# Score tiles in single-head jobs, and small matmul groups spread over more slots, in a hybrid decoder trunk

## The edit

Each score job becomes one head of one pair: sixteen jobs a layer of 256 columns instead of eight of 512. Inside a job the matmuls of one head run together, where the two heads alternated before. VectorE evicts each job by itself. The score tiles are placed at other points of the step list (tile 0 earlier, tile 3 later), `chunk_b`, the second retention product and `inverse_yt` of level 16 get slots of their own, the two halves of the retention product change places, and some jobs get other banks.

```diff
-    s += [("copy", "rq0"), ("copy", "rq1"), ("bonus",), ("rotate", "rq0"),
-          ("copy", "rk0"), ("rotate", "rq1"), ("scores", 0), ("scores", 1), ("copy", "rk1"), ("rotate", "rk0"), ("to_rows", "v"), ("scores", 2),
-          ("scores", 3), ("wide", 0, 0), ("wide", 0, 1), ("rotate", "rk1"), ("wide", 0, 2), ("wide", 0, 3),
+    s += [("copy", "rq0"), ("copy", "rq1"), ("bonus",), ("rotate", "rq0"), ("scores", 0),
+          ("copy", "rk0"), ("rotate", "rq1"), ("scores", 1), ("copy", "rk1"), ("rotate", "rk0"), ("to_rows", "v"), ("scores", 2),
+          ("wide", 0, 0), ("wide", 0, 1), ("rotate", "rk1"), ("scores", 3), ("wide", 0, 2), ("wide", 0, 3),
...
+    after[4] += [("retain_values", 1), ("retain_out", 1)]
     after[5] += [("ret_low",)]
-    for i, step in [(INV0, ("inverse_x", 16)), (INV0, ("chunk_b",)), (INV0, ("retain_values", 1)), (INV0, ("retain_out", 1)),
-                    (INV0 + 1, ("inverse_y", 16)), (INV0 + 1, ("inverse_yt", 16)),
+    for i, step in [(3, ("chunk_b",)), (INV0, ("inverse_x", 16)), (INV0 + 1, ("inverse_y", 16)), (INV0 + 2, ("inverse_yt", 16)),
...
-                any6(f"rows_{step[1]}{p}", 1, (2, 3) if step[1] == "v" else (4, 5, 6, 7))
+                any6(f"rows_{step[1]}{p}", 1, (2, 3, 4, 5, 6, 7) if step[1] == "v" else (4, 5, 6, 7))
         elif kind == "scores":
-            for hh in range(2):
-                any6(f"scores{step[1]}{hh}", 1, (2, 3, 4, 5, 6, 7) if step[1] < 2 else (4, 5, 6, 7))
+            for p in range(2):
+                for hh in range(2):
+                    any6(f"scores{step[1]}{p}{hh}", 1, (2, 3, 4, 5, 6, 7) if step[1] < 3 else (4, 5, 6, 7))
...
-            layer += [(f"yt{step[1]}_0", 7, 1), (f"yt{step[1]}_1", 2, 1)]
+            layer += [(f"yt{step[1]}_0", 7, 1), (f"yt{step[1]}_1", 5, 1)]
...
-            layer += [("b0", 7, 1), ("b1", 3, 1)]
+            layer += [("b0", 5, 1), ("b1", 6, 1)]
...
                 def scores(t):                                   # TensorE
-                    banks = [begin(f"scores{t}{hh}", layer) for hh in range(2)]
-                    for p in range(2):
-                        for src, c0 in ((PI, 0), (TA, 128)):
+                    for p in range(2):
+                        for hh in range(2):
+                            job = f"scores{t}{p}{hh}"
+                            b = begin(job, layer)
+                            hr = slice(64 * hh, 64 * hh + 64)
                             for c in (2 * t, 2 * t + 1):
...
-                                to = slice(256 * p + c0, 256 * p + c0 + 128)
-                                for hh in range(2):
-                                    hr = head_rows(hh)
-                                    ins = mm(banks[hh][head_rows(c % 2), to], src[hr, p, cs], AR[hr, :, p, ps_], start=True, stop=True)
+                                o = b[64 * (c % 2):64 * (c % 2) + 64, :]
+                                mm(o[:, 0:128], PI[hr, p, cs], AR[hr, :, p, ps_], start=True, stop=True)
+                                ins = mm(o[:, 128:256], TA[hr, p, cs], AR[hr, :, p, ps_], start=True, stop=True)
+                            end(ins, job, layer)
...
                     yb = begin(f"ret_y{p}", layer)               # the products of the inner scores
+                    for c in range(NT): ...                      # now first, start=c == 0
                     for c in range(1, NT): ...                   # those of the state, now last
-                    for c in range(NT): ...
...
                 def scores(t):                                   # VectorE
-                    for hh in range(2):
-                        tt(SC[:, slot(t, hh):slot(t, hh) + 3:2, :], ps(job, layer)[:, :].rearrange("p (a c) -> p a c", a=2),
-                           const("score_mask").unsqueeze(1).to_broadcast([P, 2, 256]), ALU.mult)
+                    for p in range(2):
+                        for hh in range(2):
+                            tt(SC[:, slot(t, 2 * p + hh), :], ps(job, layer)[:, 0:256], const("score_mask"), ALU.mult)
```

More of the change, by code:

```diff
@@ L582, in blocks_out @@
             def blocks_out(layer):
-                sp.wait_ge(*read("scores31", layer))
+                sp.wait_ge(*read("scores311", layer))
                 for c in range(2):
@@ L913, in scores @@
                                 ps_ = slice(chunk_place(c) * CH, (chunk_place(c) + 1) * CH)
-                                to = slice(256 * p + c0, 256 * p + c0 + 128)
-                                for hh in range(2):
-                                    hr = head_rows(hh)
-                                    ins = mm(banks[hh][head_rows(c % 2), to], src[hr, p, cs], AR[hr, :, p, ps_], start=True, stop=True)
-                                    if (p, c0, c) == (1, 128, 2 * t + 1):
-                                        end(ins, f"scores{t}{hh}", layer)
+                                o = b[64 * (c % 2):64 * (c % 2) + 64, :]
+                                mm(o[:, 0:128], PI[hr, p, cs], AR[hr, :, p, ps_], start=True, stop=True)
+                                ins = mm(o[:, 128:256], TA[hr, p, cs], AR[hr, :, p, ps_], start=True, stop=True)
+                            end(ins, job, layer)
                 def inverse_x(n):
@@ L1136, in retain_values @@
                     yb = begin(f"ret_y{p}", layer)
+                    for c in range(NT):
+                        ts = slice(c * P, (c + 1) * P)
+                        for hh in range(2):
+                            h, hr = 2 * p + hh, slice(64 * hh, 64 * hh + 64)
+                            mm(yb[hr, ts], rows["rv"][:, c, h * N:(h + 1) * N], RSB[:, hh, ts], start=c == 0, stop=False, skip_group_check=True)
                     for c in range(1, NT):
@@ L1140, in retain_values @@
                             hr = slice(64 * hh, 64 * hh + 64)
-                            mm(yb[hr, ts], RST[hr, p, c - 1, :], RQ[hr, p, ts], start=c == 1, stop=False, skip_group_check=True)
-                    for c in range(NT):
-                        ts = slice(c * P, (c + 1) * P)
-                        for hh in range(2):
-                            h, hr = 2 * p + hh, slice(64 * hh, 64 * hh + 64)
-                            ins = mm(yb[hr, ts], rows["rv"][:, c, h * N:(h + 1) * N], RSB[:, hh, ts], start=False, stop=c == NT - 1, skip_group_check=True)
+                            ins = mm(yb[hr, ts], RST[hr, p, c - 1, :], RQ[hr, p, ts], start=False, stop=c == NT - 1, skip_group_check=True)
                     end(ins, f"ret_y{p}", layer)
@@ L1354, in copy @@
                     if job in ("mq0", "mk0"):
-                        act.wait_ge(*full("scores31", layer))
+                        act.wait_ge(*full("scores311", layer))
                     dst = {"mq": MQ, "mk": MK}.get(job[:2], RRAW)[:, p, :]
@@ L1705, in scores @@
                 def scores(t):
-                    for hh in range(2):
-                        job = f"scores{t}{hh}"
-                        dve.wait_ge(*full(job, layer))
-                        tt(SC[:, slot(t, hh):slot(t, hh) + 3:2, :], ps(job, layer)[:, :].rearrange("p (a c) -> p a c", a=2),
-                           const("score_mask").unsqueeze(1).to_broadcast([P, 2, 256]), ALU.mult).then_inc(done(job, layer), 1)
+                    for p in range(2):
+                        for hh in range(2):
+                            job = f"scores{t}{p}{hh}"
+                            dve.wait_ge(*full(job, layer))
+                            tt(SC[:, slot(t, 2 * p + hh), :], ps(job, layer)[:, 0:256], const("score_mask"), ALU.mult).then_inc(done(job, layer), 1)
                 def mask(level):
```

## The computation

```python
def hybrid_layer(x, ...):
    h = rmsnorm(x, norm_w)
    p_rwkv, p_conv, p_moba, p_ret = split(h @ w_in)
    y_rwkv = rwkv7_time_mix(...) * silu(gate)
    ...
    y_ret = retention_chunkwise(q, k, v) * silu(gate)
    return x + concatenate([y_rwkv, y_conv, y_moba, y_ret]) @ w_out

def step(state, inp):               # rwkv7, one position, per head of 64
    r_t, w_t, k_t, v_t, kk_t, a_t = inp
    s_kk = einsum('bhij,bhj->bhi', state, kk_t)
    state = state * w_t - s_kk * (kk_t * a_t) + v_t * k_t
    y_t = einsum('bhij,bhj->bhi', state, r_t)

def step(R, inp):                   # retention, one chunk of 128
    inner = einsum('bhnd,bhmd->bhnm', qc, kc) * decay_intra
    y = einsum('bhnm,bhmd->bhnd', inner, vc) + einsum('bhnd,bhde->bhne', qc * q_decay, R)
```

## The kernel as it stood

| what | before |
|---|---|
| time, median of 3 runs | 588.39 us (588.18 to 588.77) |
| time of the profiled execution | 588.39 us |
| span of the profiled execution | 586.6 us |
| TensorE matmul busy | 578.5 us (99%) |
| TensorE weight load busy | 469.3 us (80%) |
| VectorE busy | 369.5 us (63%) |
| ScalarE busy | 275.2 us (47%) |
| GpSimd busy | 251.4 us (43%) |
| mean granted TensorE clock | 0.998 |

### Its profile

How to read it: one execution, slowest core, us unless ns; L and a number is a source line. 1 busy time by engine, 2 the same in 40 slices (tenths; PEclk the granted TensorE clock), 3 DMA queues, 4 the chain that set the end, 5 groups by cost and what they waited for, 6 DMA issues and landing times.

```text
span 586.6 us, 12056 instructions
## 1 busy us (share of the span) xinstructions
PE 578.5 (99%) x4924; PEld 469.3 (80%) x4924; DVE 369.5 (63%) x620; ACT 275.2 (47%) x547; POOL 251.4 (43%) x197
## 2 busy tenths in 40 slices
PE   9999999999999999999999999999999999999995
PEld 7978888888877777888898788888888677788884
DVE  4999975473168558674444897937414874778173
ACT  6485331354164465433757643223524525735253
POOL 5846451056831313435435555402494313246340
PEclk9999999999999999999999999999999999999999
DMA  9556635065422121354544433423634121224513
GB/s 280 161 163 205 190 76 115 0 146 130 118 63 73 38 73 43 111 176 139 162 126 125 109 100 83 119 33 109 139 96 111 37 74 37 73 72 144 175 40 144
DMA packets 103370, 64.63 MB, mean 110 GB/s; under 512 B 29023, under 2 KB 94227, under 8 KB 103188
## 3 DMA queue, kind: packets, MB, share of 16 engines
q1 hardware_dynamic: 103316, 63.86, 39.2%
HBM read 55.71 MB, written 8.14 MB: 109 GB/s over the span
## 4 chain that ended last, share of the span: by engine, by line
PE 94%; DVE 3%; DMA 2%; issue 0%; SPq 0%; ACT 0%; POOL 0%; ACTq 0%; DVEq 0%; POOLq 0%
PE bank L755 17%; PE bank L758 16%; PE bank L757 15%; PE bank L1177 5%; PE bank L1175 5%; PE bank L1176 5%; PE bank L838 3%; PE bank L839 2%; PE bank L840 2%; PE bank L974 2%; PE bank L1001 2%; PE bank L985 2%; PE bank L717 1%; PE bank L801 1%; PE bank L902 1%; PE bank L802 1%
## 5 line engine op out<-in xcount | busy, mean ns | idle before, releaser
L689 POOL TENSOR_TENSOR w_lo<-w_raw,w_hi 128x512 fp32r<-128x512 f32 x156 | 219.2, 1425 | 294.8 <-ACT w_hi L1249 293.4
L755 PE MATMUL bank<-act_hi,w_hi 128*128 128x512 f32 x432 | 174.3, 404 | 0.0
L758 PE MATMUL bank<-act_lo,w_hi 128*128 128x512 f32 x432 | 168.7, 390 | 0.0
L757 PE MATMUL bank<-act_hi,w_lo 128*128 128x512 f32 x416 | 162.5, 391 | 0.0
L1249 ACT ACTIVATE w_hi<-w_raw 128x512 fp32r<-128x512 f32 x140 | 80.1, 620 | 77.7 <-PE bank L840 28.2
L755 PEld LDWEIGHTS bank<-act_hi,w_hi 128*128 128x128 f32 x432 | 81.1, 188 | 26.2 <-issue 9.4
L758 PEld LDWEIGHTS bank<-act_lo,w_hi 128*128 128x128 f32 x432 | 81.1, 188 | 17.4
L757 PEld LDWEIGHTS bank<-act_hi,w_lo 128*128 128x128 f32 x416 | 78.2, 188 | 14.6
L1175 PE MATMUL bank<-w_hi,act_hi 128*128 128x512 f32 x128 | 50.0, 391 | 0.0
L1177 PE MATMUL bank<-w_hi,act_lo 128*128 128x512 f32 x128 | 49.8, 389 | 0.0
L1176 PE MATMUL bank<-w_lo,act_hi 128*128 128x512 f32 x128 | 49.8, 389 | 0.0
(11 more groups left out here) (205 smaller groups left out, 953.0 us busy)
## 6 DMA issues: line engine op xcount, KB each, us to landing
w_raw<-in_w_in_dram SPq DMA_DIRECT2D x62, 512.0 KB, 4.0
w_raw<-in_w_out_dram SPq DMA_DIRECT2D x16, 512.0 KB, 3.9
pages<-in_x_dram SPq DMA_DIRECT2D x4, 512.0 KB, 6.0
x_or_y<-in_x_dram SPq DMA_DIRECT2D x4, 512.0 KB, 4.2
x_scratch<-x_or_y SPq DMA_DIRECT2D x4, 512.0 KB, 3.8
x_or_y<-x_scratch SPq DMA_DIRECT2D x4, 512.0 KB, 3.7
out_dram<-pages SPq DMA_DIRECT2D x8, 256.0 KB, 2.3
bias_scratch<-pages SPq DMA_DIRECT2D x1, 1280.0 KB, 7.8
```

Of the source, the lines that this page charges most:

```text
L689: ins = pool.tensor_tensor(low, raw, w_hi[:, i % HI, k, 0:n].bitcast(F32), ALU.subtract)
L755: mm(b[:, :], hi, act_hi[:, k, :], start=n == 0, stop=False)
L757: mm(b[:, :], lo, act_hi[:, k, :], start=False, stop=False)
L758: ins = mm(b[:, :], hi, act_lo[:, k, :], start=False, stop=n == KT - 1)
```

## Timing with the edit

Slower: a run takes 0.64% more time than it did.

The kernel takes 592.53 us (median of 5 runs, 591.79 to 592.68) against 588.39 us before: ratio 1.0064, 95% interval 1.0054 to 1.0076. It is slower by 4.1 us, past the end of the predicted range.

The account below looks back on a forecast made before the run. The prediction took TensorE, busy in 99% of the span, as the bound: about 0.6 us for order plus 1.5 us for boundaries less 0.5 us of waiting gave +1.6 us, taken a little lower as 589.8 us, range 587.9 to 592.0.

Parts of the forecast that it names:

- That TensorE bounds the kernel and that the number of groups decides: Whole kernel: TensorE busy in 99% of the span; same matmuls, in another order and in more separate groups.
- The cost of a boundary: Score, inverse, value and retention groups: ten more boundaries at 0.1 to 0.2 us each, an estimated 1.5 us.
- The order inside a score tile: Score jobs: four records in a row share a quarter, 32 ns each instead of 30, about 0.6 us over 256 records.
- The gain of the transfer wait: First inverse product: its 0.22 us wait for a transfer goes in both layers with `chunk_b` ahead, about 0.5 us gained.
- VectorE has room: Block inverse chain: VectorE's idle 1.69, 2.24 and 2.74 us absorb the fourth score tile's 5 us delay; smaller evictions off the path.

## Afterwards

### Why the prediction was right in its direction and wrong in its size

The main cause: the change cuts the small matmuls of the chunked mixers, which run on quarters (some of the retention products on halves) of TensorE's array, into ten more separate groups, that is, runs of small matmuls between two large ones of 128x512 (score products from two groups a layer to four, inverse, value and retention products from two to five; two layers), and each separate group costs TensorE, which is busy for 99% of the span, about 0.4 us whatever it holds. With the new places of the score tiles alone the kernel took 590.11 us and those stages grew by 0.40 us for each added group; with the new slots of the inverse and retention steps alone it took 590.56 us, 0.38 us for each added group in the layer where no wait went. The two increases, 1.6 and 2.1 us over 588.48, add up to 3.7 of the 4.1 us. Cutting every score tile of the changed kernel in two once more, with the same matmuls, took 595.71 us, 0.38 us for each of eight further groups.

- **That TensorE bounds the kernel and that the number of groups decides: right.** No other engine's work set the time, and the number of recorded matmuls stayed at 4924.
- **The cost of a boundary: the step that failed.** The prediction put 0.1 to 0.2 us on each of ten more groups, 1.5 us in all. It read the exit of one group from the trace, 0.34 us from the first large matmul behind it to the second instead of 0.23, and priced a group by about that much. The runs show about 0.4 us a group, four parts of which the exit was one. The entry is 0.09 us late (0.32 instead of 0.23). The records of a group that stands alone take 0.15 to 0.18 us longer: two score tiles with the heads alternating took 1.90 us in one group and take 1.04 us each alone, and the 64 records of `chunk_b` took 0.94 us inside a group and take 1.09 alone. The exit is 0.1 us late, and a few hundredths lie in the large matmuls behind. The entry stood in the trace of before, ahead of the group whose exit was read (81.68 to 82.00):

```profile
81.68 0.39 PE L758 MATMUL bank<-act_lo,w_hi 128*128 128x512 f32 x1
```

  Ten groups at 0.4 us are 4.0 us in place of 1.5.
- **The order inside a score tile: the size near, the mechanism not.** The prediction gave 0.6 us for four records in a row in the same quarter, each a little slower. With the two heads alternating again in the changed kernel, the score stages are 0.39 us shorter in the trace, 0.05 us a tile; the times, 592.59 and 592.53 us, do not show it. But in the first half of a tile the records keep 31 ns each, against a mean of 30 before; they do not even start in the program's order, as eight of one matmul line start before the first of the line that takes turns with it. The loss lies in the second half of the tile, so the nearness of 0.6 to 0.39 is luck.
- **The gain of the transfer wait: right in kind, in one layer only.** The prediction took 0.5 us off for both layers. The first layer gives 0.28 us, the second had no wait to lose: its group of inverse products is entered 0.32 us after a large matmul, the ordinary entry, and the view of TensorE's waits before has that wait once:

```profile
PE bank L931 <- DMA pages<-t_scratch: 0.2, 1, 0.2
```

  With the score tiles moved alone the same 0.28 us came off, since TensorE then reaches that product later.
- **VectorE has room: right.** Its smaller evictions and the later fourth tile were said to stay off the path. In VectorE's timeline after, the evictions of the fourth score tile begin at 98.81 us, and the value evictions (L1860) that follow the first block rows start later and with less idle time:

```profile
98.81 1.42 DVE L1711 TENSOR_TENSOR pages<-bank,constants 128x256 f32<-128x256 f32 x4 [2.52 <-PE bank L919]
...
111.26 0.42 DVE L1860 TENSOR_TENSOR pages<-bank,constants 128x256 f32<-128x256 f32 x1
...
112.66 0.42 DVE L1860 TENSOR_TENSOR pages<-bank,constants 128x256 f32<-128x256 f32 x1 [0.98 <-ACT pages L1341]
...
119.51 0.42 DVE L1860 TENSOR_TENSOR pages<-bank,constants 128x256 f32<-128x256 f32 x1 [2.75 <-ACT pages L1341]
```

  The first two ran at 108.64 and 111.31 us before, after waits of 1.69 and 2.24 us; the last, at 118.15 us, waited 2.74 us and still waits 2.75. Its start moved by 1.36 us, as TensorE's own transposes did (116.96 to 118.32): by the end of the stage the delay is taken up, and no wait of TensorE for VectorE is new in the view of its waits after.

With the measured sizes the sum closes: ten groups at 0.39 us, 0.39 us for the order, less 0.28 us of waiting, is 4.0 us; the stages in the trace grew by 3.97 us and the runs by 4.1. The 0.39 us a group is the mean of the ten, from the traces of the two kernels with one half of the change each.

Part of a group's cost is the change of the array from whole to quarters and back. One fp32 matmul of 64 columns put ahead of 54 projections of the kernel before cost 0.42 us each on a quarter (611.40 us) and 0.26 us on the whole array (602.46 us), on average over places of several kinds; between two large matmuls it is 0.45 and 0.22 us in the traces. The Trainium skill, "TensorEngine Tiling (Array Packing)", section Tiling Modes, says that changing the tiling mode, and not merely the tile, drains TensorE. This case's trace agrees: the quarter is entered 0.32 us behind a large matmul and holds the next for 0.26 us, the whole-array one 0.23 and 0.14; the quarter's weights are loaded only as its matmul starts, the whole array's 0.23 us ahead. How the late exit, which comes behind the whole-array matmul as well, arises was not taken apart.

### What to carry to other kernels

Where one engine is busy from end to end and waits for nothing, spreading its small work over more slots can't hide anything: count the separate groups, read from the trace what one costs, entry, end and exit together, and multiply (here 0.4 us each). Keep small matmuls on a divided array together in as few groups as the data allows, and split one only where the time line shows a wait in front of it that is longer than a group's cost; the wait removed here was 0.28 us. To size such a cost, compare the same work alone and inside a larger group over the whole stretch between two undisturbed large matmuls, not at one edge.

### What the runs showed of the hardware that was not expected

- A group of matmuls on quarters of the array costs about 0.4 us beyond its work, nearly alike for the inverse, value and retention groups of 28 to 64 records (0.38 on average), for 32 records of 128 columns (0.40) and for 16 (0.38). A single matmul of two records between large ones costs 0.45 us with its work.
- Four records in a row in the same quarter in the program hardly cost anything inside a group: 31 ns each against 30 with the heads alternating. In the trace the records of the four quarters start side by side and not in the program's order. The penalty is in the second half, 0.05 us a tile.
- A short fp32 matmul on the whole array between large ones is not free either: 0.22 us for 64 columns, of which 0.08 us is the late exit (0.31 us from the first large one behind it to the second, instead of 0.23).
